# Expert weights in transfers of 2 MB with 16 KB rows, and the gather's feature order to match

## What was changed

The ring's slots become pairs: two neighbouring slots are one tensor of four rows for each partition. Where both slots of a pair hold the weights of experts 2 to 14 (and expert 1's down weights), one transfer of 2 MB fills them, after both are free, and counts on the first slot's semaphore alone; each partition gets four neighbouring rows (16 KB). The feature chunks of the gather are taken in steps of four to match, for all experts. Weights that still come as single slots take the halves of the same order.

```diff
@@ -50,6 +50,14 @@
+def with_one_before(i):
+    for l in range(2):
+        for u in range(1, EXPERTS - 1):
+            if i == u_dn(l, u) + 1 or (u > 1 and i in (u_gu(l, u) + 1, u_gu(l, u) + 3)):
+                return True
+    return False
+
+
...
@@ -61,7 +69,8 @@
-        ring = [sb(f"ring{n}", [P, 2, D]) for n in range(RING)]
+        pairs = [sb(f"ring{n}", [P, 4, D]) for n in range(RING // 2)]
+        ring = [pairs[n // 2][:, n % 2 * 2:n % 2 * 2 + 2, :] for n in range(RING)]
         ident = sb("ident", [P, P])
         tri = sb("tri", [P, P])
...
@@ -219,8 +228,12 @@
             return ring[i % RING], ring_in[i % RING]
+        def pair_at(i):
+            return pairs[i % RING // 2], ring_in[i % RING]
+
         def landed(i):
-            return 16 * (i // RING + 1)
+
+            return 16 * sum(not with_one_before(j) for j in range(i % RING, i + 1, RING))
...
@@ -259,11 +272,30 @@
                 else:
                     sp.wait_ge(gated, 2)
-                sp.dma_start(side[n], w_gu[l, ORDER[1], (n + 2) * 256:(n + 3) * 256, :].rearrange("(p j) n -> p j n", j=2)
+                sp.dma_start(side[n], w_gu[l, ORDER[1], 512:D, :].rearrange("(p a j) n -> p a j n", a=2, j=2)[:, n]
                              ).then_inc(side_in[n], 16)
+            def load_pair(i0, src):
+
+                buf, got = pair_at(i0)
+                free_slot(i0)
+                free_slot(i0 + 1)
+                sp.dma_start(buf[:, :, :], src.rearrange("(p j) n -> p j n", j=4)).then_inc(got, 16)
+
+            def load_up(i0, src):
+
+                for a in range(src.shape[0] // 512):
+                    part = src[a * 512:(a + 1) * 512, :]
+                    if with_one_before(i0 + 2 * a + 1):
+                        load_pair(i0 + 2 * a, part)
+                    else:
+                        load_down(i0 + 2 * a, part)
+
             def load_down(i0, src):
+                if with_one_before(i0 + 1):
+                    load_pair(i0, src)
+                    return
                 v = src.rearrange("(p q j) n -> p q j n", q=2, j=2)
                 for q in range(2):
...
@@ -313,18 +345,18 @@
             load(U_O, w_in[:, 2048:3072])
             load(U_WO, w_out_a[0])
-            load(u_gu(0, 0), w_gu[0, ORDER[0]])
+            load_up(u_gu(0, 0), w_gu[0, ORDER[0]])
             for l in range(2):
                 for n, src in enumerate((ln_g, ln_b)):
                     sp.dma_start(norm_col[:, l, n, :].rearrange("p (a j) -> p a j", j=2),
                                  src[l, 0].rearrange("(a p j) -> p a j", p=P, j=2)).then_inc(cols_in, 16)
             for u in range(EXPERTS):
                 if u == 3:
-                    load(u_gu(0, 4), w_gu[0, ORDER[4], 0:HALF])
+                    load_up(u_gu(0, 4), w_gu[0, ORDER[4], 0:HALF])
                     load_side(0, 1)
-                    load(u_gu(0, 4) + 2, w_gu[0, ORDER[4], HALF:D])
+                    load_up(u_gu(0, 4) + 2, w_gu[0, ORDER[4], HALF:D])
                 elif u + 1 < EXPERTS:
-                    load(u_gu(0, u + 1), w_gu[0, ORDER[u + 1], 0:D if u else HALF])
+                    load_up(u_gu(0, u + 1), w_gu[0, ORDER[u + 1], 0:D if u else HALF])
                 if u == 2:
                     load_side(0, 0)
...
@@ -335,17 +367,17 @@
             load(U_Q, w_q_b[0])
             load_by_head(U_WOB, w_out_b[0])
-            load(u_gu(1, 0), w_gu[1, ORDER[0]])
-            load(u_gu(1, 1), w_gu[1, ORDER[1], 0:HALF])
+            load_up(u_gu(1, 0), w_gu[1, ORDER[0]])
+            load_up(u_gu(1, 1), w_gu[1, ORDER[1], 0:HALF])
             load_down(u_dn(1, 0), w_down[1, ORDER[0]])
             spill(0)
             for u in range(1, EXPERTS):
                 if u == 3:
-                    load(u_gu(1, 4), w_gu[1, ORDER[4], 0:HALF])
+                    load_up(u_gu(1, 4), w_gu[1, ORDER[4], 0:HALF])
                     load_side(1, 1)
-                    load(u_gu(1, 4) + 2, w_gu[1, ORDER[4], HALF:D])
+                    load_up(u_gu(1, 4) + 2, w_gu[1, ORDER[4], HALF:D])
                 elif u + 1 < EXPERTS:
-                    load(u_gu(1, u + 1), w_gu[1, ORDER[u + 1]])
+                    load_up(u_gu(1, u + 1), w_gu[1, ORDER[u + 1]])
                 if u == 2:
                     load_side(1, 0)
...
@@ -422,6 +454,10 @@
                 return src[:, t, k // 2 * 256:(k // 2 + 1) * 256].rearrange("p (n j) -> p j n", j=2)[:, k % 2]
+            def rows4_of(src, t, k):
+
+                return src[:, t, k // 4 * 512:(k // 4 + 1) * 512].rearrange("p (n j) -> p j n", j=4)[:, k % 4]
+
             def turn(src, n, t, j, bank0):
...
@@ -650,9 +686,9 @@
                         to, table = pb[bank][:, (k % 4) * P:(k % 4 + 1) * P], pick[m % 2][:, t, :, :].rearrange("p e s -> p (e s)")
                         if m:
-                            last = nc.tensor.transpose(to, rows_of(h, t, k), table)
+                            last = nc.tensor.transpose(to, rows4_of(h, t, k), table)
                         else:
-                            last = mm(to, rows_of(h, t, k), table, start=True, stop=True)
+                            last = mm(to, rows4_of(h, t, k), table, start=True, stop=True)
                     last.then_inc(x_got, 1)
```

More of the change, by code:

```diff
@@ L295, in spill @@
                                 if k < KC:
-                                    src = w_gu[l, bass.ds(e, 1), kk // 2 * 256:(kk // 2 + 1) * 256, :].rearrange(
-                                        "a (p j) n -> j (a p) n", j=2)[kk % 2]
+                                    src = w_gu[l, bass.ds(e, 1), kk // 4 * 512:(kk // 4 + 1) * 512, :].rearrange(
+                                        "a (p j) n -> j (a p) n", j=4)[kk % 4]
                                 else:
@@ L798, in overflow @@
                                     for t in range(NT):
-                                        last = mm(pb[1][:, (k % 4) * P:(k % 4 + 1) * P], rows_of(h, t, k),
+                                        last = mm(pb[1][:, (k % 4) * P:(k % 4 + 1) * P], rows4_of(h, t, k),
                                                   pick1[:, t, :, :].rearrange("p e s -> p (e s)"),
```

## The computation

```python
def _grouped_moe(x, w_router, b_router, w_gu, w_down):
    ...
    gate = (jax.nn.one_hot(idx, N_EXPERTS, dtype=jnp.float32) * w[..., None]).sum(1)
    out = jnp.zeros_like(t)
    for e in range(N_EXPERTS):
        g, u = jnp.split(t @ w_gu[e], 2, axis=-1)      # w_gu[e]: 1024 x 1024
        y = (jax.nn.silu(g) * u) @ w_down[e]           # w_down[e]: 512 x 1024
        out = out + gate[:, e:e + 1].astype(y.dtype) * y
```

## Where the time went without the edit

| | |
|---|---|
| median of three runs | 660.45 us |
| the profiled execution, span | 658.3 us |
| TensorE matmul busy | 640.0 us (97%) |
| TensorE weight load busy | 285.7 us (43%) |
| VectorE / ScalarE busy | 293.5 / 147.1 us |
| granted TensorE clock | full in all but the last of 40 slices |
| HBM read, mean over the span | 229.87 MB, 351 GB/s |
| DMA rate in the expert stretches, most slices of the page | 420 to 422 GB/s |
| chain that ended last | PE 94%, DVE 3%, DMA 1%, ACT 1% |

### Its profile

The page is one execution under the profiler, slowest core; times in us unless marked ns, Lnnn a source line. Parts: engine busy times, 40 slices in busy tenths (PEclk is TensorE's granted clock), DMA queues, the critical chain, the costliest instruction groups (busy, mean ns, idle before and its releaser), DMA issues.

```text
span 658.3 us, 7154 instructions
## 1 busy us (share of the span) xinstructions
PE 640.0 (97%) x2742; PEld 285.7 (43%) x2742; DVE 293.5 (45%) x774; ACT 147.1 (22%) x331; POOL 18.6 (3%) x37
## 2 busy tenths in 40 slices
PE   6999999999999999999999999999999999999993
PEld 5854564564333333333334455555333333333331
DVE  0010303367436345344266356668444435436356
ACT  1030343231121121121223042333121021021122
POOL 2030200000000000000000000100000000000000
PEclk9999999999999999999999999999999999999998
DMA  8999935256999999999999991947999999999981
GB/s 296 389 402 331 425 151 213 106 209 248 420 421 422 421 421 422 421 421 421 422 418 411 421 399 42 371 149 262 394 419 421 422 420 421 420 421 422 420 367 64
DMA packets 41446, 231.42 MB, mean 352 GB/s; under 512 B 10169, under 2 KB 10169, under 8 KB 15810
## 3 DMA queue, kind: packets, MB, share of 16 engines
q1 hardware_dynamic: 36976, 230.72, 86.3%
q10 hardware_dynamic: 4434, 0.21, 0.5%
HBM read 229.87 MB, written 1.05 MB: 351 GB/s over the span
## 4 chain that ended last, share of the span: by engine, by line
PE 94%; DVE 3%; DMA 1%; ACT 1%; issue 0%; SPq 0%; DVEq 0%; ACTq 0%
PE pb L680 34%; PE pb L479 20%; PE pb L710 16%; PE pb L538 5%; PE pb L730 4%; PE pb L848 2%; PE pb L653 2%; PE pb L429 1%; PE pb L632 1%; PE pb L655 1%; PE pb L447 1%; DVE bufC L1473 1%; DMA ring<-in_w_in_a 1%; PE pb L894 1%; PE pb L596 1%; PE pb L436 1%
## 5 line engine op out<-in xcount | busy, mean ns | idle before, releaser
L479 PE MATMUL pb<-ring,hT 128*128 128x512 f32 x320 | 144.8, 598 | 0.1
L710 PE MATMUL pb<-ring,bufC 128*64 128x512 f32 x512 | 116.4, 596 | 0.9 <-DVE bufC L1473 0.9
L680 PE MATMUL pb<-ring,hT 128*64 128x512 f32 x512 | 113.5, 593 | 0.0
L680 PE MATMUL pb<-ring,bufB 128*64 128x512 f32 x480 | 106.4, 593 | 0.0
L1473 DVE STREAM_TRANSPOSE bufC<-bufC 32x128 f32<-32x128 f32 x256 | 103.1, 403 | 3.8
L1499 DVE COPY bufA<-pb 32x512 f32<-32x512 f32 x64 | 43.7, 683 | 118.2 <-PE pb L710 117.1
L479 PEld LDWEIGHTS pb<-ring,hT 128*128 128x128 f32 x320 | 58.3, 190 | 64.0 <-issue 62.0
L680 PEld LDWEIGHTS pb<-ring,hT 128*64 128x64 f32 x512 | 36.4, 137 | 71.5 <-issue 71.5
L710 PEld LDWEIGHTS pb<-ring,bufC 128*64 128x64 f32 x512 | 34.8, 137 | 68.1 <-issue 64.9
L680 PEld LDWEIGHTS pb<-ring,bufB 128*64 128x64 f32 x480 | 33.9, 137 | 67.2 <-issue 65.4
L1072 ACT ACTIVATE bufA<-pb 32x512 f32<-32x512 f32 x64 | 37.7, 589 | 111.1 <-PE pb L710 110.3
(11 more groups left out here) (246 smaller groups left out, 432.9 us busy)
## 6 DMA issues: line engine op xcount, KB each, us to landing
ring<-in_w_gu SPq DMA_DIRECT2D x124, 1024.0 KB, 21.7
ring<-in_w_down SPq DMA_DIRECT2D x64, 1024.0 KB, 21.6
ring<-in_w_in_a SPq DMA_DIRECT2D x11, 1024.0 KB, 18.9
ring<-in_w_out_a SPq DMA_DIRECT2D x4, 1024.0 KB, 20.9
ring<-in_w_q_b SPq DMA_DIRECT2D x4, 1024.0 KB, 22.9
ring<-in_w_out_b SPq DMA_DIRECT2D x4, 1024.0 KB, 24.2
bufA<-in_w_gu SPq DMA_DIRECT2D x2, 1024.0 KB, 6.4
hT<-in_w_gu SPq DMA_DIRECT2D x2, 1024.0 KB, 8.8
```

Source lines behind the costliest of these rows:

```text
L479: last = mm(pb[bank][:, :], hT[:, k, t * P:(t + 1) * P], slot(i0 + k // 2)[0][:, k % 2, c * HALF:(c + 1) * HALF], start=k == 0, stop=k == ...
L680: last = mm(pb[0][c * 64:(c + 1) * 64, :].rearrange("p (a n) -> p a n", a=2), xe[m % 2][:, k, g * SLOTS:(g + 1) * SLOTS], w.rearrange("p ( ...
L710: last = mm(to[c * 64:(c + 1) * 64, :], heT[u == EXPERTS - 1][:, (2 * hf + j) * 64:(2 * hf + j + 1) * 64], w[:, j, c * HALF:(c + 1) * HALF ...
```

## Expected

The prediction took TensorE to set the time almost everywhere. It added 2.3 us for the gather and 0.7 us for the later stream to 660.45, rounded to 663.5 us, with a range of 660.2 to 673.5 us.

## Measured

The edit cost 1.2% of the run time.

The changed kernel takes 669.54 us, the median of four runs (667.79 to 670.25), beside 660.60 us (660.17 to 662.52) for the kernel before: a ratio of 1.0124 with a 95% interval of 1.0102 to 1.0146. It is slower by about 9 us.

A forecast was written before the change was run, and what follows sets the result against it.

The forecast's parts named there:

- the direction: Whole kernel: slower by over 0.2% at a chance of 0.60, within 0.2% 0.36, faster 0.04.
- the largest term: Gather transposes reading h at a step of four instead of two: 2.3 us added over 96 of them.
- TensorE sets the time, and faster transfers buy almost nothing: Almost everywhere in the run TensorE sets the time; the ring's stock just covers the weight stream, so faster transfers gain almost nothing.
- The slower gather costs 2.3 us in the 96 transposes and at most 1.5 us in the 64 matmul passes: Gather at a step of four: 2.3 us in transposes, at most 1.5 us in matmuls, partly in other waits.
- The upper end of the range: Gather: every element on its own line doubles the load, about 100 ns on each of 160 instructions, near 13 us.
- The stream restarts 2 us later and longer rows win part of it back, 0.7 us in all: Layer 1 weight stream: pairs go about 2 us later, longer rows may run a per cent faster; 0.7 us counted.
- The sum: Whole kernel: 660.45 + 2.3 + 0.7, rounded to 663.5 us.
- the two gather terms: Gather at a step of four: 2.3 us for 96 transposes and at most 1.5 us for 64 matmuls.

The follow-up runs named there:

- the last kernel: The changed kernel with round 0's gather matmuls of the second four feature chunks at a step of six, the rest at four: 668.77 us in one run.

## Review

### Why the prediction had the direction right and the largest term wrong

The main cause: round 0's gather, the only part of it done as ordinary float32 matmuls, reads h as weights at a step of four floats (16 bytes), and each of its 64 passes then needs 327 ns for the weight load instead of 196 ns. The loads follow each other almost without a gap, so these matmuls take 15.7 instead of 8.6 us: 7.1 us. They stand ahead of the first expert of each layer, where TensorE has almost no slack: at the full clock the stretch from the first of them to the first expert grew by 3.0 us in a layer (11.36 to 14.32 us), 5.9 us in both. With the gather alone at a step of two again, and all 2 MB transfers kept, the kernel took 660.16 us (0.9997 of the kernel before). With 1 MB transfers again and the step of four kept, it took 668.52 us (1.0125). So the step of four does it, and the transfers do not. The rest of the loss is a lower clock at the same place.

Point by point:

- *TensorE sets the time, and faster transfers buy almost nothing.* Right. The stream's rate in layer 1 rose from 421 to 428 GB/s with 2 MB transfers of 16 KB rows, and the kernel with pair transfers and the old gather was level with the one before.
- *The slower gather costs 2.3 us in the 96 transposes and at most 1.5 us in the 64 matmul passes.* This is the step that failed. The two were sized from one observation, 110 ns for a transpose of adjacent data against 134 ns at a step of two, and carried to four as if the next doubling cost the same again; and the matmuls' part was left out of the sum, as if it went into other waits. The transposes cost 0.1 us (14.7 to 14.8 us): their load is 208 ns at two and 210 at four. The matmuls cost 7.1 us, nearly five times the bound given. At two their load was 196 ns, hardly above the 192 ns that adjacent features took; at four it was 327 ns, with nothing to hide it. Transposes were taken as a measure for matmuls, and they are a different case.
- *The direction* was in part luck: of the 3.0 us that made the forecast slower, 2.3 us were expected in transposes that did not slow down.
- *The upper end of the range*, about 100 ns on each of 160 instructions and 13 us in all, expected a load that grows by that much and had the wrong count: 131 ns more on 64 passes, of which 111 ns each show in the matmuls' busy time, and 2 ns on the 96 transposes. Because of this case the range reached as far as the measured time.
- *The stream restarts 2 us later and longer rows win part of it back, 0.7 us in all.* The parts were right: 1.76 us later, 1.7% faster. The wait appears when the gather is fast: with the old gather and the pairs TensorE waited 0.7 us for expert 15's down weights (1.3 us where the step of two began 8 bytes further on), with a gather of adjacent features 2.3 us. In the changed kernel it is 0.2 us; that the slow gather gives the stream time before it is needed fits this.
- *The sum* of 663.5 us was 3.0 us above before and the measured median is 9 us above it. With the measured 5.9 us in place of the two gather terms and 0.2 us for the stream it is 666.6 us; the falls of the clock (next points) are most of what is left.
- *The clock* was not thought of. In the changed kernel's profile the granted clock fell to 1.2 GHz at about 150.2 us, as the second eight of layer 0's slow gather matmuls began, and came back at about 153.7 us; the stretch ahead of the first expert grew by 3.8 us there, against 3.0 us in layer 1. In the kernel with single transfers and the step of four it fell in both layers, and the stretches grew by 4.4 and 3.9 us. So a fall cost 0.8 to 1.4 us. All three kernels with a step of four or more had such a fall there (the one with single transfers and the one with a step of six in both layers), and none of the five with a step of one, two or three. The other fall, near 70 us and worth 1.7 us, is not the change's: it stood also in the profiles of the kernels with a step of one and of three, and not in that with a step of six or in that with single transfers.
- *The timed runs* show the same by their mean granted clock. Of 13 runs of the kernel before, nine had 0.996 or 0.997 and took 659.8 to 660.8 us, and four had 0.993 or 0.994 and took 662.1 to 662.9 us. All four runs of the changed kernel and all four of the kernel with single transfers had 0.988 to 0.991. By the profiles one fall is some 3.4 us at half the clock, which lowers the mean over 660 us by 0.0026, and the idle end of the kernel lowers it by 0.003 to 0.004; by this estimate each of these eight runs had two or three falls, and the kernel before none or one.

The Trainium skill's page "SBUF — State Buffer", section "Door 1: The DMA port swizzle (why `[64,N]` ≈ `[32,N]`)", says that SBUF has lines of 16 bytes, that at least two reads of a line are needed for full speed, and that a read that moves to a new line pays. By that rule a step of two floats is free and one of four is not; for matmuls the runs agree (192 ns at one, 196 at two, 327 at four). The same note draws from it that 4 fp32 can be strided for free; taken as a step of four floats, the 327 ns speak against it. Transposes do not fit the rule: 140 ns at one, 208 at two, and no more at four. The measurement decides in both.

What stays open: why transposes pay already at two and never again, why the clock falls at the slow gather matmuls, and why it falls near 70 us in some executions only. A round 0 gather done as transposes was not tried.

### What to carry to other kernels

A layout change that lengthens a transfer's rows moves a step into whatever reads the other operand; price that read with the very kind of instruction that makes it, since for the same new step the 96 transposes took 0.1 us more here and the 64 matmul passes 7.1 us, 111 ns each. Look first at runs of short matmuls whose weight loads already fill them (here 128 columns, one every 120 to 130 ns, and loads busy for 8.3 of 8.6 us): they have nothing to hide a slower load under. And where a stream has a stock ahead of a bound engine, as here, a 1.7% better rate may bring nothing: with it and the old gather the kernel took 660.16 us, against 660.35 us.

### What the runs showed of the hardware

The load of 128 columns of float32 weights in an ordinary matmul, by step in floats: 192 ns at one, 196 at two, 198 at two when begun 8 bytes further on, 261 at three, 327 at four (325 in the last kernel), 316 at six. It is flat, rises and is nearly flat again. Other loads of adjacent data took 137 ns for 64 columns and 190 ns for 128, which is 0.83 ns a column over a fixed 84 ns. An estimate that fits: the columns take the longer of 0.83 ns each or 1.9 ns for each new 16 byte line. A step of two opens half a line for each element wherever it begins, three opens three quarters, four and six a whole one. That gives 206, 266 and 327 ns for two, three, and four or more; measured are 196 to 198, 261 and 316 to 327. It is a reading of these points made after them, and was not tested further.

The loads of float32 transposes were 140 ns at one, 208 at two, 199 at three and 210 at four: another rule, which the estimate does not cover.

A run of slow gather matmuls hardly noticed the lower clock: eight of them took 1.96 us at the full clock and 2.06 us at the lower one, where two fill matmuls of 512 columns took 0.86 us at the full clock and 1.62 to 1.71 us wholly or mostly at the lower.
